# Query and key turns of the last unit inside its projection, and a reordered tail, in a decoder layer on eight cores

### What does this kernel compute?

```python
def reference(x, positions, ...):
    cos, sin = rope_tables(positions)
    h = x
    for layer in range(DEPTH):
        hn = rms_norm(h, attn_norm_gain[layer])
        proj = hn @ w_in[layer]
        qa, ka, va, qb, kb, vb = jnp.split(proj, SPLITS, axis=-1)
        ...
        qb = apply_partial_rope(rms_norm(qb, q_norm_b[layer]), cos, sin)
        kb = apply_partial_rope(rms_norm(kb, k_norm_b[layer]), cos, sin)
        oa, _ = banded_attention(qa.reshape(b, s, N_KV_HEADS_A, GROUP_A, HEAD_DIM), ka, va,
                                 WINDOW_A - 1, sinks_a[layer].reshape(N_KV_HEADS_A, GROUP_A))
        ob = dilated_attention(qb, kb, vb)
        mix = jnp.concatenate([oa.reshape(b, s, WIDTH_QA), ob.reshape(b, s, WIDTH_B)], axis=-1)
        h = h + mix @ w_out[layer]
        hn = rms_norm(h, mlp_norm_gain[layer])
        h = h + jnp.square(jax.nn.relu(hn @ w_up[layer])) @ w_down[layer]
    return h
```

### What was edited?

In the last unit the turn of the queries of mixer B moves to gap 20 of the projection and that of the first key group to gap 22. In the tail the turns of the mix start before the root of the last norm, the second key group turns after the first output piece, and the first two beats of attention, which are the scores of query tile 0, stand after the third and the fourth output piece. The third key group turns after the fifth. The scores of query tile 0 read key tiles 0 to 7 alone, and the wait for the third group now stands ahead of the scores of query tile 1 (`gi % 4 == 2`). The beats at which the early MLP pieces are rounded are renumbered by the two beats taken off the list.

```diff
-EARLY_BEATS = (6, 8, 10, 11)
+EARLY_BEATS = (4, 6, 8, 9)
...
+            g[20] += turn_group("q", u, 0)
+            g[22] += turn_group("k_b", u, 0)
             g[24] += [("turn_m", t, 0) for t in range(Q_TILES)]
...
-    tail = [("norm", GROUP_AT["k_b", u, 8]), ("norm_root", GROUP_AT["k_b", u, 8])]
     early = IN_PIECES + OUT_PIECES
-    for filler in (turn_group("q", u, 0), [("turn_m", 0, 1)], [("turn_m", 1, 1)], turn_group("k_b", u, 0),
-                   turn_group("k_b", u, 4), turn_group("k_b", u, 8)):
+    beats = attention_beats(items(u, "b"))
+    tail = [("norm", GROUP_AT["k_b", u, 8]), ("turn_m", 0, 1), ("norm_root", GROUP_AT["k_b", u, 8])]
+    for filler in (turn_group("k_b", u, 4), [("turn_m", 1, 1)], beats.pop(0), beats.pop(0), turn_group("k_b", u, 8)):
         tail += [out[0].pop(0)] + filler
-    beats = attention_beats(items(u, "b"))
+    tail.append(out[0].pop(0))
...
                     if group == "b":
-                        turned += turn_group("k_b", u, 0) + turn_group("k_b", u, 4) + turn_group("k_b", u, 8)
+                        turned += turn_group("k_b", u, 0) + turn_group("k_b", u, 4)
                     else:
                         turned += turn_group("k_a", 0, 0) + turn_group("k_a", 0, 3)
                     for s in turned:
+                        freed(pe, s)
+                if group == "b" and gi % 4 == 2 and k == 0:
+
+                    for s in turn_group("k_b", u, 8):
                         freed(pe, s)
```

### Where does the old version spend its time?

One profiled execution on the slowest core, in us unless ns is written; L12 is line 12 of the kernel. 1 busy time (PEld: TensorE's weight loads), 2 busy tenths in 40 slices (PEclk: granted clock), 3 DMA queues, 4 the chain that ended last, 5 costly groups with the idle time before them and its releaser, 6 DMA issues. The chain is left out here.

```text
span 527.4 us, 9475 instructions; the slowest of 8 cores (522.3 to 527.4 us)
## 1 busy us (share of the span) xinstructions
PE 496.4 (94%) x3607; PEld 466.9 (89%) x3607; DVE 308.8 (59%) x608; ACT 250.7 (48%) x472; POOL 130.6 (25%) x260
## 2 busy tenths in 40 slices
PE   5868999989999899999999699999999999999996
PEld 4868998989999899989998598899989989989985
DVE  2486658586457673487765456445555555555553
ACT  3666844545336352356543244265455455455450
POOL 1212389580733624335506100000000000000000
PEclk8798999999999999999999889999999999999999
DMA  5575402121002110022220031086665665665622
GB/s 155 173 214 184 180 2 80 45 78 37 5 1 81 42 40 1 1 81 93 100 90 0 33 129 40 1 262 182 195 186 178 196 185 178 197 182 179 199 81 80
DMA packets 17468, 57.57 MB, mean 109 GB/s; under 512 B 2832, under 2 KB 2832, under 8 KB 17424
## 3 DMA queue, kind: packets, MB, share of 16 engines
q1 hardware_dynamic: 17424, 56.97, 34.2%
HBM read 55.92 MB, written 1.05 MB: 108 GB/s over the span
## 5 line engine op out<-in xcount | busy, mean ns | idle before, releaser
L1048 PE MATMUL proj_ps<-w_hi,xT_hi 128*128 128x256 f32 x456 | 134.3, 294 | 2.0 <-DVE w_lo L853 1.6
L1049 PE MATMUL proj_ps<-w_lo,xT_hi 128*128 128x256 f32 x456 | 129.7, 284 | 0.0
L1050 PE MATMUL proj_ps<-w_hi,xT_lo 128*128 128x256 f32 x456 | 129.6, 284 | 0.0
L1258 DVE TENSOR_TENSOR w_lo<-w_stage,w_hi 128x1024 fp32r<-128x1024 f32 x60 | 73.6, 1226 | 31.3 <-ACT w_hi L1235 31.3
L1048 PEld LDWEIGHTS proj_ps<-w_hi,xT_hi 128*128 128x128 f32 x456 | 88.1, 193 | 3.4 <-DVE w_lo L853 2.6
L1049 PEld LDWEIGHTS proj_ps<-w_lo,xT_hi 128*128 128x128 f32 x456 | 88.2, 193 | 0.2
L1050 PEld LDWEIGHTS proj_ps<-w_hi,xT_lo 128*128 128x128 f32 x456 | 87.9, 193 | 0.0
L1235 ACT ACTIVATE w_hi<-w_stage 128x1024 fp32r<-128x1024 f32 x60 | 63.1, 1051 | 30.0 <-PE s_ps L1307 29.5
L1156 PE MATMUL up_ps<-xT_hi,w_hi 128*128 128x256 f32 (+1 forms) x272 | 76.6, 282 | 0.5 <-PEq L342 0.3
L1158 PE MATMUL up_ps<-xT_hi,w_lo 128*128 128x256 f32 (+1 forms) x272 | 76.5, 281 | 0.0
L1157 PE MATMUL up_ps<-xT_lo,w_hi 128*128 128x256 f32 (+1 forms) x272 | 76.5, 281 | 0.0
(11 more groups left out here) (128 smaller groups left out, 928.2 us busy)
## 6 DMA issues: line engine op xcount, KB each, us to landing
w_stage<-w_up_in SPq DMA_DIRECT2D x32, 512.0 KB, 3.4
w_stage<-w_down_in SPq DMA_DIRECT2D x32, 512.0 KB, 4.4
w_stage<-w_in_in SPq DMA_DIRECT2D x16, 512.0 KB, 4.4
probs<-x_in SPq DMA_DIRECT2D x10, 512.0 KB, 7.7
w_stage<-w_out_in SPq DMA_DIRECT2D x8, 512.0 KB, 3.5
w_stage<-w_in_in SPq DMA_DIRECT2D x4, 256.0 KB, 5.4
own_rows<-x_in SPq DMA_DIRECT2D x2, 512.0 KB, 4.8
layer_out<-y SPq DMA_DIRECT2D x4, 256.0 KB, 2.2
```

What stands on the lines that cost most here:

```text
L1048: nc.tensor.matmul(out, xT_hi[:, t, k, :], hi[:, :, k, :], start=(k == 0), stop=False)
L1049: nc.tensor.matmul(out, xT_hi[:, t, k, :], lo[:, :, k, :], start=False, stop=False)
L1050: ins = nc.tensor.matmul(out, xT_lo[:, t, k, :], hi[:, :, k, :], start=False, stop=(k == KT - 1))
L1258: nc.vector.tensor_tensor(w_lo[:, slot, :], stage[:, k % STAGES_2, :], w_hi[:, slot, :].bitcast(F32), ALU.subtract).then_inc(w_lo_done, 1)
```

### How fast was the old version?

| | |
|---|---|
| time, median of 3 runs | 527.58 us (527.24 to 529.04) |
| the profiled execution: its own time | 529.18 us |
| its span on the slowest core, core 0 | 527.4 us (all cores 522.3 to 527.4) |
| mean granted TensorE clock by core | 0.979 to 0.987 |
| TensorE busy with products | 94% of the span |
| VectorE, ScalarE, GpSimd busy | 59%, 48%, 25% |

### Faster or slower?

New time over old: 0.9908, so faster.

| | before | with the change |
|---|---|---|
| time, median of 4 runs each on one chip | 528.23 us (527.24 to 529.04) | 523.72 us (522.60 to 524.40) |
| ratio, 95% interval | | 0.9908 (0.9881 to 0.9935) |
| profiled execution: time, span of its slowest core | 529.18 us, 527.4 us (core 0) | 522.60 us, 520.8 us (core 2) |
| spans of all cores | 522.3 to 527.4 us | 515.1 to 520.8 us |

The kernel is faster by 4.5 us; the interval of the ratio puts that at 3.4 to 6.3 us. A few executions in which the cores of a die showed a much lower clock throughout are left out of all ratios and of the experiments' medians.

The account below looks back on a forecast made before the run. The prediction took TensorE, standing still between the last projection and the last unit's first probabilities, as the bound. Less 3.3 us of waits and 3.3 us of clock, 527.6 us became 521.0 us, range 518.4 to 523.8 us.

Parts of the forecast that it names:

- the path runs through TensorE's waits in the tail: Last projection to last unit's first probabilities: three TensorE waits, 4.8 us in all, on the path that sets the end.
- their copies no longer pile up ahead of the mix: Query and first key turns go into the projection; query copies, ScalarE 1.55 us and VectorE 1.73 us, leave the tail.
- fills most of the 0.9 us wait: After the last projection: the mix turn, now first, fills most of TensorE's 0.9 us wait for ScalarE's read.
- Of 4.8 us of waits I expect 1.5 us to stay: TensorE's tail waits: 1.5 us left, some for third keys' copies, some new in the projection; 3.3 us saved.
- the strongest way to lose: Moved copies hold a projection transpose buffer, second keys' norm slips, waits only move, clock dips stay: about 530 us; slower 0.03.
- About 3.3 us come back: TensorE's clock in the tail, 0.79 over 8 us and 0.83 over 10 us: of 3.4 us lost, 3.3 return at best.

### Why was the prediction right in its direction and too large in its size?

The prediction forecast 521.0 us, 6.6 us less than before, with 518.4 to 523.8 us as the range. Measured were 523.72 us, 4.5 us less (3.4 to 6.3 by the interval of the ratio 0.9908, 0.9881 to 0.9935): inside the range, but by only 0.1 us.

The main cause of the gain is the order of the tail. Before, the last turn of the mix and that of the third keys stood right ahead of the product that reads them, so TensorE waited out the two copies of each, 1.5 and 2.4 us, and the first output piece stood right behind the last projected tile, whose reads by ScalarE and VectorE cost 0.9 us. Around these waits TensorE's clock fell (0.79 over 8 us, 0.83 over 10 us on core 0). With the change other turns, output pieces or scores stand between a result and its user, and the first scores no longer wait for the third keys: the three waits came to 0.5, 0 and 0.4 us and the clock to 1.00 on all cores. With the tail reordered alone, this later wait included and both moved turns left in the tail, the kernel took 0.9874 (0.9835 to 0.9912) of the time before; with the two turns moved alone it took 1.0001 (0.9983 to 1.0019). The later wait's share is put at about 1 us from a timeline and was not measured by itself.

Point by point:

- That the path runs through TensorE's waits in the tail, and that time won there is kept, was right. From the last attention product of the unit before to the first turn for the MLP the slowest core of the profile took 61.3 us before and 54.9 us with the change; from there to the end every core took 195.1 to 195.6 us in both, so nothing was lost again.
- That the query and first key turns unload ScalarE and VectorE, so that "their copies no longer pile up ahead of the mix", was wrong as a reason. With these two turns moved alone all three waits were found again at 0.9, 1.5 and 2.4 us. What the two longer ones held was the latency of one turn and its own two copies, not a queue of other copies ahead of it. The copies of the queries had delayed the mix by one further wait of 0.3 us alone, which the forecast did not count.
- That the mix turn, put first, "fills most of the 0.9 us wait" held for about half of it: 0.5 us stayed.
- "Of 4.8 us of waits I expect 1.5 us to stay" was too small: 0.5 + 0.4 us stayed, and 1.4 us came up new, 2.3 us together. The new one is a mild form of what the prediction named as the strongest way to lose, that the moved copies hold a transpose buffer in the projection. The queries' copies (1.73 us of VectorE) came just ahead of the second keys' norm and of the probabilities' copy that frees the transpose bank, and the first keys' turn waited for it. With the query turn three gaps earlier this wait was gone on every core, and the kernel took 0.9876 (0.9857 to 0.9895) of the time before; the interval overlaps with that of the change's 0.9908.
- "About 3.3 us come back" from the clock held only for some cores. Before, five of the eight cores had two stretches at half clock in the tail and three had one. The kernel before with useless products in its waits, whose clock stayed at 1.00, was 2.8 us shorter in the tail than the first kind of core and 1.2 us shorter than the second, and took 0.9955 (0.9938 to 0.9973) of the time in all. The forecast took one core's rows for all.
- So the term that was mis-sized most is the clock: up to 3.3 us forecast, 2.8 or 1.2 us measured, by core. The waits left or new came to 2.3 us, not 1.5 us. Yet the way at full clock, from the kernel with filled waits to the change, fell by 3.4 us (58.4 to 54.9), as much as the 3.3 us that the forecast took from the waits: of the 0.9 us by which this exceeds 4.8 - 2.3 us, 0.3 us are the uncounted wait, and the rest is not traced to a cause. A core gained 6.4 or 4.8 us, by its clock. For a core like the one whose rows were read the forecast of 6.6 us was nearly right; the 4.5 us of the median agree with the other kind, and 6.4 us lie just outside the interval.
- What else lies between 4.5 and 6.4 us is not settled. The cores of one execution reach the last unit at different times (the last attention product of the unit before started at 267.2 to 271.0 us before and at 265.0 to 270.5 us after), and the slowest core is one that comes late there. The lateness goes with the clock of the first 55 us, which this change doesn't touch: it was 0.88 on every core that came at 269.6 us or later, in both profiles, and 0.91 or 0.94 on every core that came at 268.5 us or earlier. With four runs a side this scatter is of the size of what is missing; twelve later executions of the kernel before have a median of 529.0 us, 0.8 us above the four.

### What carries over to other kernels?

In an engine that works in order, look at the distance between a step and the one that uses its result, counted in work that stands between, before unloading other engines: here reordering the same steps, with one wait put where its result is needed, won all, and moving steps away won nothing. A step moved into a full stretch brings its copies along, so look at what VectorE has just behind it; three gaps further up the same turn cost no wait. And where short waits cluster, read the clock on every core: here waits of 4.8 us cost another 2.8 us by it on some cores and 1.2 us on others.

### What did the runs show of the hardware?

TensorE's clock fell, from 2.4 to 1.2 GHz for a time (granted clock 0.50 from 294 to 296 us on core 0 before), around waits of at most 2.4 us, and whether it did was not fixed by the waits: with the two turns moved alone and waits of 0.9, 1.5 and 2.4 us on every core, the granted clock from 300 to 310 us was 0.66 on core 1, 0.83 on core 7 and 1.00 on core 2. With useless transposes in the waits it was 1.00 on all eight cores, so work that nobody reads keeps the clock as well as other work, and a kernel with more products ended earlier (0.9955).

The Trainium skill's page "TensorE: Matmul & The Clock Gate" (What's actually happening) says that a monitor sets TensorE's clock by how busy the engine has been of late; the run with filled waits agrees, at 1.00 in place of 0.79 and 0.83.
